# End of the first layer's mixer: square root and gelu placed ahead of the later exponentials, and the output projection's recurrence half interleaved with the last attention groups

### What does this kernel compute?

```python
def rglru_mixer(xg, xr, conv_w, conv_b, wa, ba, wx, bx, lam):
    xc = causal_dwconv(xr, conv_w, conv_b)
    ...
    log_a = -LRU_C * gate_r * jax.nn.softplus(-lam.astype(F32))
    a = jnp.exp(log_a)
    b_in = jnp.sqrt(-jnp.expm1(2.0 * log_a)) * (gate_i * xc.astype(F32))
    ...
    _, hseq = lax.associative_scan(combine, (a, b_in), axis=1)
    y = hseq * jax.nn.gelu(xg.astype(F32), approximate=True)

def even_layer(...):
    u = rmsnorm(h, mix_norm) @ w_in
    q, k, v, qi, ki, wi, xg, xr = _split(u, ...)
    o_a = dsa_mixer(q, k, v, qi, ki, wi)
    o_b = rglru_mixer(xg, xr, ...)
    h = h + jnp.concatenate([o_a, o_b], axis=-1) @ w_out
    h = h + swiglu(rmsnorm(h, ffn_norm), ffn_wg, ffn_wu, ffn_wd)
```

### What does the change do?

- ScalarE: the copy of the gate's projection (`xg`) comes after the exponentials of groups 0 and 1; then square root, transposed gate and gelu; then a load of the exponential's table, the high part of `y`, and only then the exponentials of groups 2 and 3.
- Two of the output projection's half panels get both of their parts on VectorE (`both_parts`); ScalarE makes the high part of the others as before.
- VectorE: the recurrence's squares and `b` come directly after the first two maxima; `masked(3)` and the division of attention's rows come after `y`.
- TensorE: probabilities of groups 0 and 1 are transposed ahead of the gate; the recurrence panel of `e_out0` is taken with groups 2's product and group 3's transposition between its halves, then `attend(3)`, then the recurrence panel of `e_out1` with the transposition of attention's rows between its halves.
- PSUM: `e_out0` goes from banks 0 and 1 to 6 and 7 (`e_out1` stays in 2 and 3); the second transposition of attention's rows goes to bank 4.

```diff
-        chunks[f"e_out{h}"].banks = 2 * h
+        chunks[f"e_out{h}"].banks = 6 - 4 * h
...
 def bank(g):
-    return 4 + (0, 2, 1, 3)[g % 4]
+    return 4 if g == GROUP["o_attn"] + 1 else 4 + (0, 2, 1, 3)[g % 4]
...  ScalarE
-            project("xg")
...
             exps(0)
             exps(1)
+            c = chunks["xg"]
+            a.wait_ge(half_used, ends[c.last])
+            normed(u[:, :, U_XG:U_XR], ps[:, c.banks:c.banks + 2, :], ACT.Copy, 0).then_inc(chunk_act, 1)
+            turned_probs(0)
+            a.wait_ge(lru_b1, 1)
+            a.activation(gr[:, :, :], gr[:, :, :], ACT.Sqrt).then_inc(lru_bs, 1)
             turned(lt_ps, 2, 0, xgT[:, :, tok(0)], lt_sb)
             turned(lt_ps, 3, 1, xgT[:, :, tok(1)], lt_sb)
-            turned_probs(0)
+            a.wait_ge(lt_sb, 4)
+            a.activation(xgT[:, :, :], xgT[:, :, :], ACT.Gelu_apprx_tanh).then_inc(lru_gelu, 1)
+            turned_probs(1)
+            preload(ACT.Exp)
+            a.wait_ge(lru_y, 1)
+            a.activation(xT_hi[:, 4:8, :], la[:, :, :], ACT.Copy).then_inc(lru_hi, 1)
             exps(2)
-            turned_probs(1)
             turned_probs(2)
             exps(3)
-            a.wait_ge(lru_b1, 1)
-            a.activation(gr[:, :, :], gr[:, :, :], ACT.Sqrt).then_inc(lru_bs, 1)
+            sent[0] += 2
+            a.wait_ge(hi_done, sent[0])
+            splits(ends[c.last] + SPL)
             turned_probs(3)
-            a.wait_ge(lt_sb, 4)
-            a.activation(xgT[:, :, :], xgT[:, :, :], ACT.Gelu_apprx_tanh).then_inc(lru_gelu, 1)
-            a.wait_ge(lru_y, 1)
-            a.activation(xT_hi[:, 4:8, :], la[:, :, :], ACT.Copy).then_inc(lru_hi, 1)
...  VectorE
+            def both_parts():
+                q = sent[0]
+                i, k = halves[q]
+                panel = raw[:, ring(starts, i) % RAW, k:k + HK, :]
+                v.wait_ge(raw_in[ring(starts, i) % RAW], 16 * (ring(starts, i) // RAW + 1))
+                v.wait_ge(half_used, q - SPL + 1)
+                v.tensor_copy(whi[:, q % SPL, :, :], panel).then_inc(hi_done, 1)
+                v.wait_ge(hi_done, q + 1)
+                v.tensor_tensor(wlo[:, q % SPL, :, :], panel, whi[:, q % SPL, :, :], ALU.subtract).then_inc(lo_done, 1)
+                sent[0] += 1
...
-            splits(ends[chunks["xg"].last] + LAG)
-            v.wait_ge(gate_sb, 2)
-            step(v.tensor_tensor(gi[:, :, :], gi[:, :, :], xc[:, :, :], ALU.mult))
-            masked(2)
-            v.wait_ge(lru_a, 2)
+            v.wait_ge(lru_a, 1)
             aa = xrT[:, :, 0:SEQ]
             step(v.tensor_tensor(aa, la[:, :, :], la[:, :, :], ALU.mult))
+            v.wait_ge(lru_a, 2)
             v.scalar_tensor_tensor(gr[:, :, :], aa, 1.0, gr[:, :, :], ALU.add, ALU.mult).then_inc(lru_b1, 1)
-            masked(3)
-            splits(ends[chunks["xg"].last] + SPL)
+            v.wait_ge(gate_sb, 2)
+            v.tensor_tensor(gi[:, :, :], gi[:, :, :], xc[:, :, :], ALU.mult)
+            masked(2)
+            both_parts()
             v.wait_ge(lru_bs, 1)
...
             v.tensor_tensor(la[:, :, :], aa, xgT[:, :, :], ALU.mult).then_inc(lru_y, 1)
-            attended(0)
-            attended(1)
+            masked(3)
             v.wait_ge(lru_y, 1)
             v.wait_ge(lru_hi, 1)
             v.tensor_tensor(xT_lo[:, 4:8, :], la[:, :, :], xT_hi[:, 4:8, :], ALU.subtract).then_inc(lru_lo, 1)
+            both_parts()
+            attended(0)
+            splits(ends[chunks["xg"].last] + SPL)
+            attended(1)
...  TensorE
             logits(2)
+            turn_probs(0)
+            turn_probs(1)
             pe.wait_ge(*evacuated(chunks["xg"].number))
             for t in range(NT):
                 turn_lru(U_XG, t, t)
-            turn_probs(0)
-            turn_probs(1)
             logits(3)
             pe.wait_ge(lt_sb, 4)
             attend(0)
             attend(1)
             turn_probs(2)
-            attend(2)
-            turn_probs(3)
-            attend(3)
...
+            def second_group():
+                attend(2)
+                turn_probs(3)
+
+            def turn_attended():
+                pe.wait_ge(o_sb, NT)
+                for t in range(NT):
+                    turn(GROUP["o_attn"] + t, blocks(hn[:, t, 0:HEADS * HD], 4))
+
             pe.wait_ge(lru_lo, 1)
-            pe.wait_ge(o_sb, NT)
-            out_part(0, KS)
-            for t in range(NT):
-                turn(GROUP["o_attn"] + t, blocks(hn[:, t, 0:HEADS * HD], 4))
-            out_part(1, KS)
+            out_part(0, KS, midway=second_group)
+            attend(3)
+            out_part(1, KS, midway=turn_attended)
             pe.wait_ge(tp_lo, GROUP["o_attn"] + 2)
```

### Where does the old version spend its time?

How to read it: one execution, slowest core, us unless ns; L and a number is a source line. 1 busy time by engine, 2 the same in 40 slices (tenths; PEclk the granted TensorE clock), 3 DMA queues, 4 the chain that set the end, 5 groups by cost and what they waited for, 6 DMA issues and landing times.

```text
span 1585.4 us, 18326 instructions
## 1 busy us (share of the span) xinstructions
PE 1490.4 (94%) x6972; PEld 1088.7 (69%) x6972; DVE 923.2 (58%) x1146; ACT 791.1 (50%) x962; POOL 39.2 (2%) x51
## 2 busy tenths in 40 slices
PE   6978999999999998979999899998999999999966
PEld 5867778887788887868863588734788446886325
DVE  5665544454669876579950299710998206994015
ACT  4574434443657654467830377601777105783014
POOL 0000000000000251000000000000000000000000
PEclk7998999999999998889999999999999999999998
DMA  7322645554454521099989999999999999999981
GB/s 292 133 93 94 212 159 186 186 181 144 141 189 159 199 80 53 14 370 420 420 341 420 420 420 420 419 414 421 420 419 421 411 420 420 420 420 412 420 347 40
DMA packets 66655, 458.59 MB, mean 289 GB/s; under 512 B 9216, under 2 KB 9728, under 8 KB 11904
## 3 DMA queue, kind: packets, MB, share of 16 engines
q1 hardware_dynamic: 64592, 451.33, 71.3%
q0 software_dynamic: 1008, 4.19, 0.7%
q10 hardware_dynamic: 960, 1.82, 0.3%
HBM read 456.26 MB, written 1.05 MB: 288 GB/s over the span
## 4 chain that ended last, share of the span: by engine, by line
PE 79%; DMA 10%; DVE 5%; ACT 4%; issue 2%; SPq 0%; DVEq 0%; ACTq 0%
PE ps L1969 20%; PE ps L1971 20%; PE ps L1970 20%; PE ps L2508 8%; DMA raw<-in_experts_dram 8%; PE ps L2532 3%; DMA in_aT_lo<-in_experts_dram 2%; PE ps L2194 1%; PE ps L1951 1%; DVE wlo L1249 1%; PE ps L2438 1%; ACT whi L684 1%; DMA raw<-in_panels_dram 1%; PE ps L2363 0%; DVE cv L1587 0%
## 5 line engine op out<-in xcount | busy, mean ns | idle before, releaser
L1249 DVE TENSOR_TENSOR wlo<-raw,whi 128x1024 fp32r<-128x1024 f32 (+2 forms) x192 | 225.8, 1195 | 180.1 <-ACT whi L684 179.2
L684 ACT ACTIVATE whi<-raw 128x1024 fp32r<-128x1024 f32 (+2 forms) x192 | 194.4, 1026 | 210.4 <-PE ps L1971 195.9
L1822 DVE TENSOR_TENSOR wlo<-raw,whi 128x1024 fp32r<-128x1024 f32 x192 | 228.7, 1221 | 55.5 <-ACT whi L1082 50.1
L1082 ACT ACTIVATE whi<-raw 128x1024 fp32r<-128x1024 f32 x192 | 200.3, 1058 | 59.4 <-PE ps L1971 36.5
L1969 PE MATMUL ps<-whi,xe_hi 128*128 128x512 f32 x448 | 177.5, 396 | 9.7 <-DVE wlo L1822 7.4
L1971 PE MATMUL ps<-whi,xe_lo 128*128 128x512 f32 x448 | 176.3, 394 | 0.0
L1970 PE MATMUL ps<-wlo,xe_hi 128*128 128x512 f32 x448 | 176.0, 393 | 0.0
L1969 PE MATMUL ps<-whi,xT_hi 128*128 128x512 f32 (+2 forms) x352 | 142.5, 405 | 11.2 <-DVE xT_lo L1457 4.9
L1970 PE MATMUL ps<-wlo,xT_hi 128*128 128x512 f32 (+2 forms) x352 | 139.8, 397 | 0.0
L1971 PE MATMUL ps<-whi,xT_lo 128*128 128x512 f32 (+2 forms) x352 | 139.7, 397 | 0.0
L1876 DVE TENSOR_TENSOR act_e<-sg_e,ps 128x512 f32<-128x512 f32 (+1 forms) x16 | 9.9, 621 | 222.4 <-PE ps L2508 222.4
(11 more groups left out here) (416 smaller groups left out, 2668.2 us busy)
## 6 DMA issues: line engine op xcount, KB each, us to landing
raw<-in_experts_dram SPq DMA_DIRECT2D x168, 1024.0 KB, 16.9
raw<-in_panels_dram SPq DMA_DIRECT2D x90, 1024.0 KB, 4.9
in_end<-in_experts_dram SPq DMA_DIRECT2D x28, 1024.0 KB, 17.6
in_xT_lo<-in_experts_dram SPq DMA_DIRECT2D x28, 1024.0 KB, 18.0
in_act<-in_experts_dram SPq DMA_DIRECT2D x28, 1024.0 KB, 17.8
hn<-in_experts_dram SPq DMA_DIRECT2D x28, 1024.0 KB, 17.0
in_pT<-in_experts_dram SPq DMA_DIRECT2D x28, 1024.0 KB, 17.0
in_aT_lo<-in_experts_dram SPq DMA_DIRECT2D x28, 1024.0 KB, 17.3
```

The source lines that it names most:

```text
L684: a.activation(whi[:, q % SPL, 0:n, 0:width], raw[:, ring(starts, i) % RAW, k:k + n, 0:width], ACT.Copy).then_inc(hi_done, 1)
L1082: a.activation(whi[:, q % SPL, :, :], panel[:, k:k + HK, :], ACT.Copy).then_inc(s.hi_done, 1)
L1249: v.tensor_tensor(wlo[:, q % SPL, 0:n, 0:width], raw[:, ring(starts, i) % RAW, k:k + n, 0:width], whi[:, q % SPL, 0:n, 0:width], ALU.subtr ...
L1822: v.tensor_tensor(wlo[:, q % SPL, :, :], panel[:, k:k + HK, :], whi[:, q % SPL, :, :], ALU.subtract).then_inc(s.lo_done, 1)
```

### How long did it take before?

| what | before |
|---|---|
| time, median of 3 runs | 1583.79 us (1581.98 to 1584.73) |
| the profiled execution: its own time, its span | 1587.34 us, 1585.4 us |
| TensorE matmul busy, share of the span | 1490.4 us, 94% |
| VectorE, ScalarE busy | 923.2 us (58%), 791.1 us (50%) |
| chain that ended last | TensorE 79%, DMA 10%, VectorE 5%, ScalarE 4%, issue 2% |
| from 100.0 to 118.5 us: TensorE busy, granted clock, DMA share | 13.35 of 18.5 us, 0.87, 0.25 |
| from 132.0 to 160.0 us: the same | 27.60 of 28.0 us, 1.00, 0.39 |
| ScalarE loads of a function table between 112 and 118 us | two, 1.28 us each |
| exponentials of one group of tile 0, of tile 1 | 1.35 us, about 1.9 us |

### What happened to the run time?

The edit saved 0.68% of the run time.

The kernel after takes 1573.68 us (median, 1571.23 to 1575.43) against 1583.65 us before: 9.97 us less, a ratio of 0.9932 with a 95% interval of 0.9914 to 0.9951. Run again beside the experiments, the ratio was 0.9941 (0.9924 to 0.9958).

A forecast was written before the change was run, and what follows sets the result against it. The recurrence's chain, not TensorE's work, was taken to bound the stretch. Panel 9.4 us earlier, less up to 3 us of half clock and perhaps 0.5 us of waits, gave 6 to 9 us off: 1576 us, range 1572.5 to 1581.

The forecast's parts named there:

- a chain through the recurrence: Before the output projection: root, scan, gelu, product and parts set the end, not TensorE's work; TensorE stands 4.89 us.
- its attention panel would begin 6 to 9 us earlier: Attention panel of the output projection, at 137.4 us before: expected net gain on this stretch, 6 to 9 us.
- the root: Square root in the recurrence: input ready at about 103.3 us, run at 114.0 us behind exponentials; forecast about 101 us.
- the gelu: Gelu after the recurrence's root: forecast to move to about 104.5 us, by the same durations.
- the low part of the recurrence's output: Last input TensorE awaits before the output projection: landed at 122.9 us before, forecast about 109.5 us.
- The idle time ahead of it: TensorE before the output projection: idle about 4 us, as the third exponentials are delayed to about 110 us.
- The size of the clock's loss: First projection matmuls at half pace after the new idle time: 2.4 us lost before, up to 3 us likely after.
- the interleaved work: TensorE from about 111.3 us: recurrence panels 10.9 us, attention products and transposition 5 us, turning 0.8 us; ends at 128.0 us.
- small waits: Waits between engines on this stretch: perhaps 0.5 us more.
- the cause given for the early root: Root runs behind the exponentials on ScalarE; the change moves it from 114.0 us to about 101 us.
- The rival, a clock that stays low: Low clock through interleaved work: 16.7 us take nearly 33 us, kernel 1588 us; chance of slower by over 0.2% was 0.05.
- That the gain lasts: After this stretch: DMA at a quarter of capacity, later expert stream starts on released buffers, so gain lasts to the end.

### Why was the prediction right, and where its account fell short?

The prediction said 1576 us, in a range of 1572.5 to 1581 us; 1573.68 us was measured. It held that TensorE waited for a chain through the recurrence, that the change would let the output projection begin near 111.3 us, and that its attention panel would begin 6 to 9 us earlier. The moves came as predicted, 0.6 to 1.3 us earlier than forecast. The profiled execution after ran 0.61 us ahead before the change acts; with that added back, the root ran at 99.8 us (forecast 101), the gelu at 103.2 us (104.5), the low part of the recurrence's output was there at 108.5 us (109.5), the projection began at 110.7 us, and the attention panel began 8.9 us earlier. The idle time ahead of it, forecast at about 4 us, was 3.18 us.

**The size of the clock's loss was too large in the forecast.** The prediction let the interleaved work end at 128.0 us with the clock up, 9.4 us earlier than before, and took off up to 3 us for half clock and 0.5 us for small waits. Half clock touched the transpositions ahead of the projection (1.97 us in place of 1.04 us) and about seven of the projection's first twelve matmuls: these took 4.28 us (110.06 to 114.34 us) in place of 2.7 us, so 1.6 us were lost there. From the projection's start to the attention panel it was 17.8 us where 16.7 us were reckoned: the two attention products and one transposition took 4.2 us in place of 5 us, the products and the clock the rest. The panel therefore began at 128.5 us by the clock of the execution before, and the net of 8.9 us was at the upper edge of the forecast. The whole kernel gained 9.97 us; the 1 us beyond the stretch lies within the noise, as the interval of the ratio, 0.9914 to 0.9951, is 7.8 to 13.6 us.

**The step that failed is the cause given for the early root.** The prediction had the root start at about 101 us, put this and the whole gain down to the root and gelu moving ahead of the exponentials, and gave no price to another move: ScalarE also stops copying four half panels of weights before the first exponential. With those copies put back in the new kernel, and the gate's copy of 1.24 us with them, root early and work interleaved, the root ran at 103.3 us in place of 99.2 us: the forecast of 101 us could not be met by the new order alone. Of the three parts (weight relief, order, interleaving), the new order is the one that gains nothing by itself:

- With the weight copies moved off ScalarE's path alone, and the root left behind the exponentials, the kernel before went to 0.9964 of its time, and the stretch up to the attention panel shrank by 5.8 of 8.9 us.
- With the order of root, gelu and exponentials changed alone it went to 1.0009, an interval that contains 1, the stretch 1.3 us longer. The recurrence is then ready early, but the last attention products are pushed back behind it, and TensorE has nothing between.
- With the order and the weight relief, but no interleaving, it reached 0.9989, the stretch 2.2 us shorter. That is worse than relief alone, and the clock is why: with products of no use added in TensorE's waits, the same kernel had the stretch 6.2 us shorter than before.
- With order and interleaving, but the copies put back, it reached 0.9967, the stretch 5.1 us shorter.

**The main cause, then.** From 93 to 105 us ScalarE works without a pause and TensorE waits for it, 2.52 us at a time in the kernel before and 4.85 us in the new kernel with the weight copies put back. Two moves shorten the stretch up to the attention panel, by nearly the same. Taking four weight copies (3.99 us) out of ScalarE's way is worth 5.8 us of the stretch by itself and 3.9 us when the rest is there. Order and interleaving together are worth 5.1 us by themselves (56.23 to 51.18 us) and 3.1 us on top of the relief: the early root supplies TensorE with recurrence products, and the interleaving uses them while ScalarE finishes attention. They overlap, 5.8 + 5.1 is more than 8.9, so no single sharing out is right, and the times of the whole kernel, 0.9964 and 0.9967, do not tell which is the larger. Interleaving without the early root wasn't tried, so that it needs the early root is argued, not shown: TensorE would have to take recurrence products ahead of the exponentials that stand before the root on ScalarE, which wait in turn for TensorE.

**The rival, a clock that stays low, was real and was avoided, not absent.** The prediction named it as the way to slower: half clock through all the interleaved work. In the new kernel it ended 2.7 us into the projection. Without interleaving TensorE ran at a granted clock of 0.50 from 104 to 124 us, and 16 attention products took 3.67 us in place of 1.89 us. Adding 18 products that compute nothing to that kernel's waits gave 4.0 us back (0.9957 in place of 0.9989). So of the 6.7 us that the interleaving is worth, some 4 are the clock's. The Trainium skill, in TensorE: Matmul & The Clock Gate, section Why this matters for your kernels, advises against idle gaps between bursts of matmuls because the clock drops to half. The run with added products agrees, with 4.0 us; but the clock fell in the kernel without them after waits of at most 1.75 us, shorter than the gaps that the page warns of.

**One rule of thumb pointed the other way.** The change splits the exponentials into two lots, with root and gelu between them, and so adds a third table load of 1.28 us. The Trainium skill, in ScalarE: Activation LUTs, section Table sets: the hidden batching unit, says to "do all the exps together, then all the sqrts". The trace agrees that a switch costs, 1.28 us each; alone the new order lengthened the stretch by 1.3 us, and it paid only together with work for TensorE.

**That the gain lasts** held: 9.6 us at the scan of the second layer, and it is in the total. It was argued from loads starting on released buffers; no run isolated that.

### What carries over to other kernels?

When an engine waits for the end of a chain, list everything that stands in front of the chain on its serial engine, the copies of weights that are needed later too. Moving those is cheap and was worth 5.8 us here by itself. Moving the chain's own step lost 1.3 us by itself, and gained 5.1 us once TensorE had something to do with it. Where matmuls are broken by waits, ask for the clock at which they run: filling waits with products, useful ones or even idle ones, can pay through the clock: 18 products whose results nobody reads gained 4.0 us.

### What did the runs show of the hardware?

The granted clock fell without a long wait. The kernel after and the one without interleaving run the same instructions up to 105 us with waits of 0.3 and 1.75 us just before; in the one the eight products behind took 1.10 us at 104.16 us, in the other 1.97 us at 104.51 us, and the clock then stayed at 0.50 through 20 us in which TensorE was busy for 14.96 us. Products of 64 columns and transpositions with waits of 1.1 and 2.3 us between them did not bring it back; the dense projection did. It took 2.7 us of the projection in both kernels (110.06 to 112.77 us, 121.80 to 124.45 us), but 5.3 us in the kernel before (122.93 to 128.22 us), so the time to recover is not fixed.

Converting a half panel (128 x 1024) to its high part took 0.68 us on VectorE against 1.05 us on ScalarE, so the moved work also became smaller. And a table switch on a full ScalarE queue cost 1.30 us from its load's start to the next function's start (97.92 to 99.22 us), with no more idle time about it.
